# Per-head buffers and one merged head loop in an HGRN gate stage, with a fused state update

**Profiler page.** The page is one execution under the profiler, slowest core; times in us unless marked ns, Lnnn a source line. Parts: engine busy times, 40 slices in busy tenths (PEclk is TensorE's granted clock), DMA queues, the critical chain, the costliest instruction groups (busy, mean ns, idle before and its releaser), DMA issues.

```text
span 4838.9 us, 54705 instructions; the slowest of 8 cores (4816.8 to 4838.9 us)
## 1 busy us (share of the span) xinstructions
PE 3659.2 (76%) x16779; PEld 1633.0 (34%) x17097; DVE 1607.1 (33%) x3389; ACT 1623.7 (34%) x2852; POOL 350.9 (7%) x408
## 2 busy tenths in 40 slices
PE   3777958787597885878957787696875978759788
PEld 1333423333243332432423333243332423324333
DVE  2425143342424224242143342424225142251422
ACT  4314152241512416125152231513425134251341
POOL 0000101001010010100100001010000100001000
PEclk8888978899798897988978898798887989879889
DMA  6572956719475194760955739384383933839317
GB/s 108 74 110 38 133 105 88 105 23 155 71 110 83 18 143 89 102 91 8 135 107 83 110 47 150 53 126 67 59 145 60 130 49 54 144 60 132 51 21 124
DMA packets 421257, 430.65 MB, mean 89 GB/s; under 512 B 8048, under 2 KB 411888, under 8 KB 420976
## 3 DMA queue, kind: packets, MB, share of 16 engines
q0 software_dynamic: 408768, 391.64, 56.1%
q1 hardware_dynamic: 7600, 18.72, 1.2%
q10 hardware_dynamic: 4608, 16.78, 0.9%
HBM read 801.93 MB, written 16.78 MB: 169 GB/s over the span
## 4 chain that ended last, share of the span: by engine, by line
PE 49%; DMA 17%; ACT 16%; DVE 11%; issue 7%; DVEq 0%; ACTq 0%; POOL 0%; POOLq 0%; SPq 0%
PE ps L232 47%; DMA sb_wr<-wd 9%; ACT sb_hs L238 4%; DMA sb_wr<-wu 4%; ACT sb_F L238 3%; ACT L238 3%; ACT sb_H L238 3%; DMA sb_ipos<-pos 2%; DMA sb_xr<-x 2%; DVE sb_H L241 2%; DVE sb_hT L241 2%; DVE sb_F L241 1%; ACT sb_M L238 1%; PE ps L235 1%; DVE sb_Sst L241 1%
## 5 line engine op out<-in xcount | busy, mean ns | idle before, releaser
L232 PE MATMUL ps<-sb_hT,sb_wr 128*128 128x512 bf16 (+2 forms) x7712 | 1716.8, 381 | 190.8 <-ACT sb_F L238 147.5
L232 PEld LDWEIGHTS ps<-sb_hT,sb_wr 128*128 128x128 bf16 (+1 forms) x7872 | 784.9, 101 | 1103.5 <-issue 255.2
L238 ACT ACTIVATE sb_re<-ps 128x512 bf16<-128x512 f32 (+1 forms) x704 | 391.0, 568 | 1116.9 <-PE ps L232 1105.9
L232 PE MATMUL ps<-sb_wr,sb_F 128*128 128x512 bf16 x2752 | 632.5, 388 | 75.8 <-DMA sb_wr<-wd 70.8
L241 DVE TENSOR_TENSOR sb_F<-sb_re,ps 128x512 bf16<-128x512 bf16 x352 | 242.2, 688 | 1004.3 <-PE ps L232 955.2
L238 ACT ACTIVATE sb_hs<-sb_xr 128x1024 bf16<-128x1024 f32 x160 | 169.0, 1056 | 1032.2 <-DVE sb_nsm L256 953.8
L232 PEld LDWEIGHTS ps<-sb_wr,sb_F 128*128 128x128 bf16 x2816 | 277.7, 100 | 427.2 <-issue 119.8
L241 DVE TENSOR_TENSOR sb_xr<-sb_xr,ps 128x512 f32<-128x512 f32 x256 | 176.0, 688 | 698.8 <-PE ps L232 698.5
L238 ACT ACT_TABLE_LOAD x170 | 218.1, 1283 | 433.8 <-DVE sb_F L241 198.8
L235 PE MATMUL ps<-sb_consts,sb_hs 128*128 128x128 bf16 x1024 | 96.9, 263 | 319.7 <-ACT sb_hs L238 319.7
L232 PE MATMUL ps<-sb_wr,sb_mixT 128*128 128x512 bf16 x1004 | 251.6, 403 | 80.1 <-DVE sb_mixT L250 72.2
(11 more groups left out here) (111 smaller groups left out, 2767.4 us busy)
## 6 DMA issues: line engine op xcount, KB each, us to landing
sb_wr<-wg POOLq DMA_DIRECT2D x80, 1024.0 KB, 10.1
sb_wr<-wu POOLq DMA_DIRECT2D x80, 1024.0 KB, 14.0
sb_wr<-w_in POOLq DMA_DIRECT2D x64, 1024.0 KB, 14.5
sb_wr<-wd POOLq DMA_DIRECT2D x64, 1024.0 KB, 16.2
sb_wr<-w_out POOLq DMA_DIRECT2D x32, 1024.0 KB, 10.1
sb_wr<-wd POOLq DMA_DIRECT2D x32, 768.0 KB, 15.9
sb_xr<-x ACTq DMA_DIRECT2D x32, 512.0 KB, 11.4
out<-sb_H SPq DMA_DIRECT2D x32, 512.0 KB, 8.7
```

Source lines behind the costliest of these rows:

```text
L232: S.op("pe", lambda e: e.matmul(out, lhsT=lhsT, rhs=rhs, start=st, stop=sp, skip_group_check=True), R, W)
L238: S.op("act", lambda e: e.activation(out=out, in_=in_, func=func, **kw), R, W)
```

**Timings so far.**

- time before, median of 2 runs: 4853.33 us (4845.48 to 4861.18)
- profiled execution, its own time: 4840.64 us
- its span on the slowest core (all cores: 4816.8 to 4838.9): 4838.9 us
- TensorE busy: 3659.2 us (76%)
- VectorE busy: 1607.1 us (33%), 3389 instructions
- ScalarE busy: 1623.7 us (34%), 2852 instructions
- ScalarE table loads: 170, 218.1 us
- granted TensorE clock, per core: 0.864 to 0.870
- chain that ended last, by engine: PE 49%, DMA 17%, ACT 16%, DVE 11%

**Reference program.**

```python
f = lb + (1.0 - lb) * jax.nn.sigmoid(f_pre)      # per channel
log_f, k = jnp.log(f), 1.0 - f
def step(S, inp):                                 # over chunks of 64
    qb, kb, lfb, ib = inp
    b = jnp.cumsum(lfb, axis=2)
    o_inter = einsum('bhtd,bhdv->bhtv', qb * exp(b), S)
    scores  = einsum('bhtd,bhtsd,bhsd->bhts', qb, decay(b), kb)   # causal
    o_intra = einsum('bhts,bhsv->bhtv', scores, ib)
    b_last = b[:, :, -1:, :]
    S = exp(b_last)[..., 0, :, None] * S + einsum('bhsd,bhsv->bhdv', kb * exp(b_last - b), ib)
    return S, o_inter + o_intra
# then: rmsnorm per head, times silu(g); beside it a spatial-gating branch (gelu, LayerNorm,
# position mixing); both concatenated -> output projection -> SwiGLU FFN. Layer 1: convolution + attention.
```

**Patch.** Buffers F1 to F3 and `small` get one tracked child per head, and a whole buffer stands for itself and its children. The two head loops become one, with the three small operations made per head inside it; the q weights are taken together with those of i and g, and q is projected per head behind i and g. The state's decay and update, two passes over 128 x 512 per chunk, become one fused pass per head over 128 x 128.

```diff
 class Buf:
-    def __init__(self, name):
+    def __init__(self, name, children=()):
+        self.children = list(children)
...
+    def _expand(bufs):
+        out = []
+        for b in bufs:
+            out.append(b)
+            out.extend(b.children)
+        return out
...
     def _track(self, op, key, ref, reads, writes, compute):
+        reads = self._expand(reads)
+        writes = self._expand(writes)
...
-        BF = [Buf("F%d" % i) for i in range(3)]
+        BFh = [[Buf("F%d_%d" % (i, h)) for h in range(4)] for i in range(3)]
+        BF = [Buf("F%d" % i, BFh[i]) for i in range(3)]
...
-        small = sb("small", [128, 256], F32); Bsmall = Buf("small")
+        Bsmh = [Buf("small_h%d" % h) for h in range(4)]
+        small = sb("small", [128, 256], F32); Bsmall = Buf("small", Bsmh)
...
-            (wti, wbi), (wtg, wbg) = wget(2)
+            (wti, wbi), (wtg, wbg), (wtq, wbq) = wget(3)
+            B1h, B2h, B3h = BFh
             for h in range(4):
-                TS(F2[:, h, :], F1[:, h, :], -1.0, ALU.mult, [B1], [B2], s2=1.0, op1=ALU.add)
-                ACT(F1[:, h, :], F1[:, h, :], AF.Ln, [B1, Bres], [B1], scale=lbc[:, 4 + h:5 + h], bias=lbc[:, h:h + 1])
-                SCAN(F3[:, h, :], rmask[:], F1[:, h, :], [B1, Bres], [B3])
+                TS(F2[:, h, :], F1[:, h, :], -1.0, ALU.mult, [B1h[h]], [B2h[h]], s2=1.0, op1=ALU.add)
+                ACT(F1[:, h, :], F1[:, h, :], AF.Ln, [B1h[h], Bres], [B1h[h]], scale=lbc[:, 4 + h:5 + h], bias=lbc[:, h:h + 1])
+                SCAN(F3[:, h, :], rmask[:], F1[:, h, :], [B1h[h], Bres], [B3h[h]])
                 pt, pb = proj_tm(wti, wbi, 0, 512, h)
                 ACT(Hb[4][:, h, :], pt[:, :], AF.Copy, [pb], [BH[4]])
                 pt, pb = proj_fm(wtg, wbg, 0, h)
                 ACT(Hb[2][:, h, :], pt[:, :], AF.Silu, [pb], [BH[2]])
-            b4 = F3[:].rearrange("p h (c t) -> p (h c) t", t=64)
-            E1 = small[:, 16:48]
-            E3 = small[:, 48:80]
-            BMID = small[:, 80:112]
-            ACT(E1, b4[:, :, 63], AF.Exp, [B3], [Bsmall])
-            ACT(E3, b4[:, :, 31], AF.Exp, [B3], [Bsmall])
-            CP(BMID, b4[:, :, 31], [B3], [Bsmall])
-            wt, wb = wget()
-            for h in range(4):
                 bh = F3[:, h, :].rearrange("p (c t) -> p c t", t=64)
-                TT(bh, bh, BMID[:, h * 8:(h + 1) * 8].unsqueeze(2).to_broadcast([128, 8, 64]), ALU.subtract, [B3, Bsmall], [B3])
-                ACT(F1[:, h, :], F3[:, h, :], AF.Exp, [B3], [B1])
-                ACT(F3[:, h, :], F3[:, h, :], AF.Exp, [B3], [B3], scale=-1.0)
-                pt, pb = proj_fm(wt, wb, 0, h)
-                TT(Hb[0][:, h, :], pt[:, :], F1[:, h, :], ALU.mult, [pb, B1], [BH[0]])
-                STT(Hb[1][:, h, :], F2[:, h, :], lbc[:, 4 + h:5 + h], F3[:, h, :], ALU.mult, ALU.mult, [B2, B3, Bres], [BH[1]])
+                hs8 = slice(h * 8, (h + 1) * 8)
+                ACT(small[:, 16:48][:, hs8], bh[:, :, 63], AF.Exp, [B3h[h]], [Bsmh[h]])
+                ACT(small[:, 48:80][:, hs8], bh[:, :, 31], AF.Exp, [B3h[h]], [Bsmh[h]])
+                CP(small[:, 80:112][:, hs8], bh[:, :, 31], [B3h[h]], [Bsmh[h]])
+                TT(bh, bh, small[:, 80:112][:, hs8].unsqueeze(2).to_broadcast([128, 8, 64]), ALU.subtract, [B3h[h], Bsmh[h]], [B3h[h]])
+                ACT(F1[:, h, :], F3[:, h, :], AF.Exp, [B3h[h]], [B1h[h]])
+                ACT(F3[:, h, :], F3[:, h, :], AF.Exp, [B3h[h]], [B3h[h]], scale=-1.0)
+                pt, pb = proj_fm(wtq, wbq, 0, h)
+                TT(Hb[0][:, h, :], pt[:, :], F1[:, h, :], ALU.mult, [pb, B1h[h]], [BH[0]])
+                STT(Hb[1][:, h, :], F2[:, h, :], lbc[:, 4 + h:5 + h], F3[:, h, :], ALU.mult, ALU.mult, [B2h[h], B3h[h], Bres], [BH[1]])
...
             for c in range(T // 64):
                 TT(SBF(c), Sst[:], E3v[:, :, c].unsqueeze(2).to_broadcast([128, 4, 128]), ALU.mult, BS + [Bsmall], [Bsb[c // 4]])
-                TT(Sst[:], Sst[:], E1v[:, :, c].unsqueeze(2).to_broadcast([128, 4, 128]), ALU.mult, BS + [Bsmall], BS)
-                TT(Sst[:], Sst[:], TU(c), ALU.add, BS + [Btu[c // 4]], BS)
+                for h in range(4):
+                    STT(Sst[:, h, :], Sst[:, h, :], E1v[:, h, c:c + 1], TU(c)[:, h, :], ALU.mult, ALU.add, [BS[h], Bsmall, Btu[c // 4]], [BS[h]])
```

More of the change, by code:

```diff
@@ L26 @@
 class Buf:
-    __slots__ = ("name", "w", "r")
-    def __init__(self, name):
+    __slots__ = ("name", "w", "r", "children")
+    def __init__(self, name, children=()):
         self.name = name
@@ L72, in _dep @@
         op.deps.append((key, ref))
+    @staticmethod
+    def _expand(bufs):
[4 more added lines that the diff above has]
+        return out
     def _track(self, op, key, ref, reads, writes, compute):
+        reads = self._expand(reads)
+        writes = self._expand(writes)
         for b in reads:
```

**Effect.** Run time went up by 0.73%.

| | before | changed |
|---|---|---|
| median of all runs | 4854.26 us (29 runs) | 4885.44 us (30 runs) |
| ratio to before, with 95% interval | 1 | 1.0073 (1.0059 to 1.0088) |
| profiled execution | 4840.64 us | 4871.04 us |
| mean span of the eight cores in it | 4828.8 us | 4857.4 us |
| VectorE busy, instructions | 1607.1 us, 3389 | 1597.3 us, 3541 |

The kernel became slower by 0.7%: 35 us by the ratio, 31 us by the medians, 28.6 us by the mean spans of the two profiled executions.

What follows compares the result with a forecast made beforehand. It took the alternating ScalarE and VectorE chain, not TensorE, to set layer 0's gate stage. 2.4 + 1.5 = 3.9 us a tile, 31 in all, less 2 for the state loop: 4853 + 31 - 2 = 4882 us, range 4852 to 4902.

Steps and rivals of the forecast that it cites:

- One chain per head: Gate stage of layer 0: merging the loops puts every operation of a head on one chain, 3.9 us a tile more.
- The small boundary operations: Gate stage: come four times, at about 0.8 us instead of 1.0 because narrower, 3 x 0.8 = 2.4 us more.
- The `1 - s` pass that moved into the chain: Gate stage, heads 1 to 3: stands behind the previous head's last VectorE pass, logarithm waits, 3 x 0.5 = 1.5 us more.
- a cause in the projections or the weights: Experiments' rival: thinner, longer projection stream lowers clock or delays weights, outside the gate stage; ratio 1.007; no chance given.
- Tables: Gate stage, ScalarE: tables still change twice a head, 1.28 us a load, so no load is saved.
- Per-head buffers free no head: Gate stage: all four sigmoids still write the whole buffer and each engine keeps program order; no size of its own.
- The state loop: Two VectorE passes of 0.69 us a chunk become four of 0.25 us: some 4 us a tile less for VectorE.
- 0.2 us a tile: State loop's saving reaching the end, 1.6 us in all; ScalarE's HGRN norms follow TensorE's projections, not the state loop.
- The prediction's total, 29 us: Whole kernel: 31 us more from the gate stage, 2 us less from the state loop, 4882 us against 4853.
- its large term, the gate stage: Layer 0's gate stage, eight tiles: merged loop costs 3.9 us a tile, 31 us in all.
- its small -1.6 us: State loop: 0.2 us a tile of VectorE's saving reaches the end, 1.6 us in all.

**Why the prediction was right, and which term was not.**

The main cause of the measured slowdown, 0.7% (26 to 35 us, by how it is measured), is the merged head loop. With that loop alone, and the state update left as it was, the kernel took 27.4 ± 2.5 us more than before (core spans on one chip), and the gate stage, from the first `1 - s` pass to the transposes, went from 33.83 to 37.57 us in each of eight tiles, 30 us in all.

**One chain per head.** The prediction said that merging puts every ScalarE and VectorE operation of a head behind the one before it, since each engine keeps its program order, and that this costs 3.9 us a tile. Measured: 3.7 us a tile. It had two parts. The small boundary operations, made four times instead of once, were put at 3 x 0.8 = 2.4 us; at 0.8 a head against 1.0 once it should have been 4 x 0.8 - 1.0 = 2.2 us. They take 0.90 us a head (665.34 to 666.24) against 1.00 us once, so 4 x 0.90 - 1.00 = 2.6 us. The `1 - s` pass that moved into the chain was put at 3 x 0.5 = 1.5 us. From the start of a head's last VectorE pass to the next link of the chain it is now 1.18 us (659.64 to 660.82) and was 0.86 us (667.31 to 668.17 in the trace before):

```profile
667.31 0.75 DVE L250 SCALAR_TENSOR_TENSOR sb_H<-sb_F,sb_lbc 128x512 bf16<-128x512 f32 x1
668.17 0.69 DVE L241 TENSOR_TENSOR sb_F<-sb_F,sb_small 128x512 f32<-128x512 f32 x1
```

That makes 3 x 0.32 = 1.0 us. The sum of the two in this tile is 3.6 us; over all tiles and cores the same distances give 2.8 and 0.9, together the stage's growth of 3.7. So one part was put too low and the other too high, and that their sum came out so close is in part luck.

**What that pass is worth if moved.** Its price against the kernel before is 1 us a tile, but its whole wait is larger: with the four `1 - s` passes ahead of the merged loop the kernel took 33 us less than the changed one (6.9 ± 2.8 us less than before), because ScalarE then stops waiting for VectorE's two closing passes as well. With the midpoint subtraction made early instead, which takes away the other wait of the chain, it took 45 us less than the changed one (19.0 ± 3.6 less than before). Both confirm the chain and speak against a cause in the projections or the weights, since each head's projections and the order in which weights are fetched were left as in the changed kernel.

**Tables.** The prediction said that no table load is saved or added. There are 170 in both. The Trainium skill, "ScalarE: Activation LUTs", What ACT_TABLE_LOAD costs, puts a load at about 1283 ns and another 1380 ns of drain behind it. The trace agrees with the first number (1.28 us), and shows no such time behind the load: SiLU ends at 664.03, the load begins at 664.04, and the next operation at 665.34, 0.02 us behind the load's end.

**Per-head buffers free no head.** The prediction said that the finer tracking gains nothing. Nearly so: with the whole buffers named again in the merged loop the gate stage was 0.6 us a tile longer, since two neighbouring VectorE passes no longer overlap, and the kernel 2.5 ± 2.3 us slower, which is not told apart from nothing. The prediction gave two reasons, the sigmoids that write the whole buffer and each engine's program order. No run separates them; all four sigmoids end before the first `1 - s` pass, so for the later heads the order of the engines is the reason that is left.

**The state loop: the term that was mis-sized.** The prediction gave VectorE some 4 us a tile less, by four narrow passes of 0.25 us in place of two of 0.69. Its own figures give 8 x (2 x 0.69 - 4 x 0.25) = 3.0 us. Measured: 2.9 us, from 19.20 to 16.33 for the whole loop, over all tiles and cores. The narrow passes take 0.346 us alone and start 0.265 us apart ((1.14 - 0.346) / 3), and a chunk went from 2.39 us (below, in the trace before) to 2.04 (706.64 to 708.68).

```profile
709.57 0.69 DVE L241 TENSOR_TENSOR sb_H<-sb_Sst,sb_small 128x512 bf16<-128x512 f32 x1
...
711.96 0.69 DVE L241 TENSOR_TENSOR sb_H<-sb_Sst,sb_small 128x512 bf16<-128x512 f32 x1
```

The Trainium skill, "VectorE: DVE Perf Modes", The TRN2 errata, gives a two-input float32 pass (N + 151) / 0.96 ns, 691 ns for 512 columns, and says that many small passes each pay the fixed part. The trace agrees for the wide passes (692 ns); the narrow fused pass, of another kind, is at 346 ns, where an estimate by the page's formula for 128 columns would be 291.

**Where the saving goes.** The prediction counted 0.2 us a tile, because ScalarE's norms would follow TensorE's projections and not the state loop. That step failed: TensorE's output matmuls, which the norms follow, read the state copies and in most tiles waited for the last one. In the single tile that was read there was next to no such wait. Over all tiles and cores, the stage in which TensorE waits for the last state copy took 2.59 us before and 1.74 with the fused pass, alone or in the changed kernel: 0.85 us a tile, 6.8 us in all. That gain did not arrive: with the fused pass alone, and the two head loops as before, the kernel was at +1.1 ± 3.1 us. Layer 0's FFN began at a lower granted clock (0.753 against 0.863 in its first 10 us) in that kernel, as it did in the changed one (0.781), and its output projection and first FFN projections took 0.72 us a tile more than in the kernel with the merged loop alone, 5.8 us in all. This shows where most of it was given back in those traces; what sets that clock stays open. The prediction's total, 29 us, stands close to the 31 us of the medians, because its large term, the gate stage, was right. For the state loop its small -1.6 us lies within what was measured, but by luck: a gain that it did not count was taken back by a loss that it did not name for this place.

**What to carry to other kernels.**

Before two loops are merged, write down each engine's order in the merged one: an operation that was hidden beneath another engine, such as a short VectorE pass here, may come to stand behind the longest wait of the iteration before. A finer dependency tracking moves nothing while the orders stay serial; first lift what depends on nothing late out of the loop (33 us here), or move an operation up to where its input is ready (45 us here, some 6 of them from swapping two passes). A stage's waits are to be read over all tiles and cores: a single tile had 0.1 us where the mean was 0.85.

**What the hardware showed beyond that.**

Whether a wait stands between the two neighbouring VectorE passes here, the last of one head and the `1 - s` pass of the next, decided if they overlap: 0.08 us of overlap without, 0.11 us of gap with it. And a saving of 0.85 us in front of a TensorE stage went together with a lower granted clock some 55 us later: the FFN's first 10 us had 0.863 before and 0.75 to 0.79 in four traces with the saving. It need not be so, and no run shows why: two further kernels with the same saving had 0.84 and 0.89.
